# An fp32 transformer kernel: last products of each stage by token tile, feed-forwards with tokens on partitions, norm scale behind the product

**Profile.** The page is one execution under the profiler, slowest core; times in us unless marked ns, Lnnn a source line. Parts: engine busy times, 40 slices in busy tenths (PEclk is TensorE's granted clock), DMA queues, the critical chain, the costliest instruction groups (busy, mean ns, idle before and its releaser), DMA issues.

```text
span 2721.1 us, 42210 instructions
## 1 busy us (share of the span) xinstructions
PE 2470.2 (91%) x17856; PEld 2272.8 (84%) x17856; DVE 1519.8 (56%) x2374; ACT 1207.7 (44%) x2003; POOL 47.3 (2%) x66
## 2 busy tenths in 40 slices
PE   7998899999899879999989979889978997988996
PEld 6998788899899878889979968679967996867995
DVE  4556676555455657655555564655545556465554
ACT  4444454444444535444444443544444444354443
POOL 0000000000000000000000000000000000000000
PEclk9999999999999989999999989799998998979998
DMA  5554244566466423455545622145544552214552
GB/s 222 191 182 134 92 126 149 157 186 187 144 186 182 133 77 125 159 158 186 186 141 186 186 86 93 47 145 186 185 138 137 186 187 74 88 63 150 185 182 83
DMA packets 110205, 400.66 MB, mean 147 GB/s; under 512 B 12224, under 2 KB 12480, under 8 KB 109632
## 3 DMA queue, kind: packets, MB, share of 16 engines
q1 hardware_dynamic: 110016, 397.96, 45.8%
HBM read 396.86 MB, written 1.05 MB: 146 GB/s over the span
## 4 chain that ended last, share of the span: by engine, by line
PE 81%; DVE 12%; ACT 4%; issue 1%; POOL 1%; DMA 0%; SPq 0%; ACTq 0%; DVEq 0%; POOLq 0%
PE ps L278 73%; DVE wlo L270 3%; PE ps L298 2%; ACT whi L263 1%; PE ps L1528 1%; DVE alo L326 1%; DVE ptmp L484 1%; PE ps L977 1%; DVE xs L489 1%; DVE sm L1025 0%; PE ps L942 0%; ACT ptmp L458 0%; DVE cv L2078 0%; ACT ahi L311 0%; PE ps L933 0%
## 5 line engine op out<-in xcount | busy, mean ns | idle before, releaser
L270 DVE TENSOR_TENSOR wlo<-raw,whi 128x1024 fp32r<-128x1024 f32 (+1 forms) x748 | 906.2, 1213 | 814.7 <-ACT whi L263 813.1
L263 ACT CAST whi<-raw 128x1024 fp32r<-128x1024 f32 (+1 forms) x748 | 776.0, 1039 | 767.7 <-PE ps L278 767.7
L278 PE MATMUL ps<-ahi,whi 128*128 128x256 f32 x3584 | 1027.4, 287 | 19.3 <-DVE alo L326 9.6
L278 PE MATMUL ps<-alo,whi 128*128 128x256 f32 x3584 | 1020.0, 285 | 0.0
L278 PE MATMUL ps<-ahi,wlo 128*128 128x256 f32 x3584 | 1019.6, 284 | 0.0
L278 PEld LDWEIGHTS ps<-ahi,whi 128*128 128x128 f32 x3584 | 693.2, 193 | 31.9 <-issue 24.5
L278 PEld LDWEIGHTS ps<-alo,whi 128*128 128x128 f32 x3584 | 693.3, 193 | 7.2 <-issue 0.5
L278 PEld LDWEIGHTS ps<-ahi,wlo 128*128 128x128 f32 x3584 | 693.1, 193 | 0.0
L278 PE MATMUL ps<-whi,yhi 128*128 128x512 f32 (+1 forms) x852 | 340.0, 399 | 19.5 <-DVE ylo L407 18.4
L278 PE MATMUL ps<-wlo,yhi 128*128 128x512 f32 (+1 forms) x852 | 338.7, 398 | 0.0
L278 PE MATMUL ps<-whi,ylo 128*128 128x512 f32 (+1 forms) x852 | 335.6, 394 | 0.0
(11 more groups left out here) (362 smaller groups left out, 2021.0 us busy)
## 6 DMA issues: line engine op xcount, KB each, us to landing
raw<-stream SPq DMA_DIRECT2D x718, 512.0 KB, 3.5
raw<-stream SPq DMA_DIRECT2D x16, 388.0 KB, 3.0
bcb<-bcs SPq DMA_DIRECT2D x9, 512.0 KB, 3.3
raw<-stream SPq DMA_DIRECT2D x8, 416.0 KB, 3.1
raw<-stream SPq DMA_DIRECT2D x4, 384.0 KB, 3.0
cst<-consts SPq DMA_DIRECT2D x1, 1328.0 KB, 7.6
msc<-misc SPq DMA_DIRECT2D x1, 1160.0 KB, 12.7
xs<-xin SPq DMA_DIRECT2D x1, 1024.0 KB, 4.8
```

The lines of the kernel that those rows point to most:

```text
L263: act.do.copy(whi[:, n % NSP, 0:w], raw[:, n % NRAW, 0:w]).then_inc(*rounded(n))
L270: dve.do.tensor_tensor(wlo[:, n % NSP, 0:w], raw[:, n % NRAW, 0:w], whi[:, n % NSP, 0:w].bitcast(F), ALU.subtract).then_inc(*rest(n))
L278: m = pe.do.matmul(o, a, b, start=(first and q == 0), stop=(last and q == n - 1))
```

**Timings so far.**

- time, median of 3 runs: 2726.82 us (2725.99 to 2728.32)
- the profiled execution: 2722.4 us, span 2721.1 us
- TensorE busy: 2470.2 us (91%)
- VectorE busy: 1519.8 us (56%)
- ScalarE busy: 1207.7 us (44%)
- DMA: 400.66 MB, mean 147 GB/s
- chain that ended last: TensorE 81%, VectorE 12%, ScalarE 4%

**Computes.**

```python
D_MODEL, SEQ, DEPTH, D_FF = 1024, 256, 2, 2816

def rmsnorm(x, g):
    return x * lax.rsqrt(jnp.mean(x * x, axis=-1, keepdims=True) + EPS) * g
def swiglu(x, w_gate, w_up, w_down):
    return (jax.nn.silu(x @ w_gate) * (x @ w_up)) @ w_down

def first_block(x, ...):
    h = x
    for l in range(DEPTH):
        h = h + 0.5 * swiglu(rmsnorm(h, ffn1_norm[l]), ...)
        z = rmsnorm(h, mix_norm[l]) @ w_in[l]
        ...
        h = h + merged @ w_out[l]
        h = h + 0.5 * swiglu(rmsnorm(h, ffn2_norm[l]), ...)
    return rmsnorm(h, final_norm)

def second_block(x, p, ...):
    for l in range(DEPTH):
        x = x + 0.5 * rms_norm(swiglu_2(rms_norm(x, ln_ffn1_pre[l]), ...), ln_ffn1_post[l])
        mix = token_mixing(rms_norm(x, ln_mix_pre[l]), ...)
        x = x + rms_norm(mix, ln_mix_post[l])
        x = x + 0.5 * rms_norm(swiglu_2(rms_norm(x, ln_ffn2_pre[l]), ...), ln_ffn2_post[l])
        gate = jax.nn.sigmoid(rms_norm(x, ln_ple_pre[l]) @ w_ple_gate[l])
        x = x + rms_norm(gate * (p[l] @ w_ple_proj[l]), ln_ple_post[l])
    return x
```

**Patch.**

- **FFN.** Gate and up come out with tokens on partitions: activations stationary, 512 weight columns moving (256 of gate, 256 of up), in 11 steps of two hidden blocks. The hidden tile is transposed on TensorE (4 transposes of 128x128 for each step) and split from PSUM.
- **Norm.** FFNs and `ple` transpose the raw stream; `rstd` is applied behind the product, as the scale of SiLU and Sigmoid and in the product with the up half. The mixers scale the stream (`xn`) ahead of plain transposes. Squares are taken by half tiles, with the factor 1/1024 inside.
- **Stage ends.** Three or four last blocks are held (`HELD`); their products for tile 0 end first, half by half, and those of tile 1 follow, half by half, with a signal after each half. Post-norm, add and next norm go by these signals. The first step of the next stage does tile 0 before tile 1; so do the first projection of `mix1` and half of the gate of `ple`, whose `p` projection now lies between the gate's halves. The output projections of the mixers (`pe_out`) end the same way.
- Two small VectorE steps of the post-norm are folded into others, and the beats are laid out anew over all stages.

The core of the diff; removed lines (their functions stand above) and the lines that only yield beats are left out.

```diff
+    HELD = {"ffn1": 3, "ffn2": 3, "mix1": 4, "ffn1_2": 4, "ffn2_2": 4, "mix2": 4, "ple": 4}
+    START = {"mix1": 3.3, "mix2": 11.1, "ple": 2.0}
+    GU = 2.72
+    STEP = 4 * GU + 2 * GU + 0.45
...
     def pe_norm(s):
         for i in range(2):
+            for hf in range(2):
+                if scaled(s):
+                    src = xn
+                    pe.wait_ge(*((norm_act if hf else norm_dve), s, i))
+                else:
+                    src = xs
+                    wait_x(pe, s, i, hf)
+                wait_banks(s, i, hf)
+                for c in range(4):
+                    o = 512 * hf + 128 * c
+                    m = pe.do.transpose(ps[:, 2 * i + hf, 128 * c:128 * c + 128], src[:, i, o:o + 128], ident)
+                m.then_inc(*turned(s, i, hf))
...
     def act_norm(s, part, l):
         for i in range(2):
+            for hf in range(2):
+                act.wait_ge(turned, s, i, hf)
+                for c in range(4 * hf, 4 * hf + 4):
+                    act.do.mul(ahi[:, c, 128 * i:128 * i + 128], ps[:, 2 * i + hf, 128 * (c % 4):128 * (c % 4) + 128],
+                               vc(GAIN[part], l, c)).then_inc(*a_hi(s, i, c))
+    def act_square(s):
+        for i in range(2):
+            for hf in range(2):
+                wait_x(act, s, i, hf)
+                h = slice(512 * hf, 512 * hf + 512)
+                act.do.activation(nsq[:, i, h], xs[:, i, h], ACT.Square, scale=1 / 32,
+                                  accum_out=stat[:, 2 * i + hf:2 * i + hf + 1]).then_inc(*square(s, i, hf))
+            if scaled(s):
+                act.wait_ge(rstd, s, i)
+                act.do.mul(xn[:, i, 512:1024], xs[:, i, 512:1024], stat[:, 6 + i:7 + i]).then_inc(*norm_act(s, i))
...
+    def dve_square(s):
+        for i in range(2):
+            dve.wait_ge(square, s, i, 1)
+            dve.do.scalar_tensor_tensor(stat[:, 4 + i:5 + i], stat[:, 2 * i:2 * i + 1], EPS, stat[:, 2 * i + 1:2 * i + 2],
+                                        ALU.add, ALU.add).then_inc(*variance(s, i))
+            if scaled(s):
+                dve.wait_ge(rstd, s, i)
+                dve.do.tensor_scalar(xn[:, i, 0:512], xs[:, i, 0:512], stat[:, 6 + i:7 + i], None,
+                                     ALU.mult).then_inc(*norm_dve(s, i))
     def pool_norm(s):
         for i in range(2):
             gp.wait_ge(variance, s, i)
+            gp.do.tensor_tensor(stat[:, 6 + i:7 + i], stat[:, 4 + i:5 + i], cc("mhalf")[:, 0:1],
                                 ALU.pow).then_inc(*rstd(s, i))
+    def pe_last(s, t, acc, h, take, wait_y, lh, begun):
+        def mm(k, i, hf):
+            return gemm(ps[:, acc + 2 * i + hf, :], [(lh(k, i), at2(held[k][1], ALL, 0, slice(512 * hf, 512 * hf + 512)))],
+                        k == 0 and not begun, k == h - 1)
+        held = []
+        for k in range(h):
+            held.append(take(k))
+            pe.wait_ge(rest, held[k][0])
+            wait_y(k)
+            if k < h - 2:
+                mm(k, 0, 0)
+                mm(k, 0, 1)
+        for hf in range(2):
+            mm(h - 2, 0, hf)
+            mm(h - 1, 0, hf).then_inc(*dense(s, "end", 0, hf))
+        t += 1.36 * h
+        for hf in range(2):
+            for k in range(h):
+                m = mm(k, 1, hf)
+                if hf and k < h - 1:
+                    m.then_inc(*dense(s, "held", k))
+                    freed(held[k][0], t + 0.68 * (h + k + 1), dense, s, "held", k)
+            m.then_inc(*dense(s, "end", 1, hf))
+        freed(held[h - 1][0], t + 1.36 * h, dense, s, "end", 1, 1)
...
     def pe_ffn(s, part, l):
+        h = HELD[part]
+        def half(q, r, i, w):
+            n = 2 * q + i
+            if n >= 3 and r == 0:
+                pe.wait_ge(hidden, s, n - 3)
+            for k in range(2):
+                if q == 0:
+                    pe.wait_ge(a_lo, s, i, max(2 * r + k, 3))
+                m = gemm(ps[:, n % 3, :], [(at2(act_pair, ALL, 2 * r + k, slice(128 * i, 128 * i + 128)),
+                                            at2(w, ALL, k, ALL))], r + k == 0, r + k == 4)
+            return m
+        def take(q, r):
+            n, w = piece(part + "_gu", l, (2 * r, 512 * q), 512, 2)
             pe.wait_ge(rest, n)
+            return n, w
+        def down(j, t):
+            n, w = piece(WEIGHT[part], l, j, 1024, 1)
+            pe.wait_ge(rest, n)
+            pe.wait_ge(h_lo, s, j // 2)
+            for i in range(2):
+                for hf in range(2):
+                    m = gemm(ps[:, 4 + 2 * i + hf, :], [(at2(y_pair, ALL, j % 4, slice(128 * i, 128 * i + 128)),
+                                                         at2(w, ALL, 0, slice(512 * hf, 512 * hf + 512)))], j == 0, False)
+            m.then_inc(*dense(s, "d", j))
+            freed(n, t + GU, dense, s, "d", j)
+        t = step_beat(s, 0)
+        held = []
+        for r in range(4):
+            held.append(take(0, r))
+            m = half(0, r, 0, held[r][1])
+        m.then_inc(*dense(s, "gu", 0, 0))
+        for r in range(4):
+            half(0, r, 1, held[r][1]).then_inc(*dense(s, "gu", 0, 1) if r == 3 else dense(s, "g", 0, r))
+            freed(held[r][0], t + GU / 2 * (5 + r), dense, s, *(("gu", 0, 1) if r == 3 else ("g", 0, r)))
+        for q in range(1, 11):
+            t = step_beat(s, q) - (2 * GU if q == 1 else 0)
+            for r in range(4):
+                n, w = take(q, r)
+                m = half(q, r, 0, w)
+                if r == 3:
+                    m.then_inc(*dense(s, "gu", q, 0))
+                half(q, r, 1, w).then_inc(*dense(s, "gu", q, 1) if r == 3 else dense(s, "g", q, r))
+                freed(n, t + GU * (r + 1), dense, s, *(("gu", q, 1) if r == 3 else ("g", q, r)))
+            for j in (2 * q - 2, 2 * q - 1):
+                if j < NFF - h:
+                    down(j, t + GU * (4 + j % 2))
+        t = step_beat(s, 10) + 4 * GU + GU * (4 - h) + 0.45
+        def wait_y(k):
+            pe.wait_ge(h_lo, s, (NFF - h + k) // 2)
+        yield from pe_last(s, t, 4, h, lambda k: piece(WEIGHT[part], l, NFF - h + k, 1024, 1), wait_y,
+                           lambda k, i: at2(y_pair, ALL, (NFF - h + k) % 4, slice(128 * i, 128 * i + 128)), True)
...
+    def pe_hidden(s):
+        for q in range(11):
+            pe.wait_ge(hidden, s, 2 * q + 1)
+            if q:
+                pe.wait_ge(h_lo, s, q - 1)
+            else:
+                pe.wait_ge(a_lo, s, 1, 7)
+            for k in range(2):
+                for i in range(2):
+                    o = 256 * k + 128 * i
+                    m = pe.do.transpose(ps[:, 3, o:o + 128], hid[:, (2 * q + i) % 4, 128 * k:128 * k + 128], ident)
+            m.then_inc(*dense(s, "turn", q))
     def act_ffn(s):
+        for q in range(11):
+            for i in range(2):
+                n = 2 * q + i
+                act.wait_ge(dense, s, "gu", q, i)
+                if q == 0:
+                    act.wait_ge(rstd, s, i)
+                if q >= 2:
+                    act.wait_ge(hidden, s, n - 4)
+                act.do.activation(sil[:, n % 4, :], ps[:, n % 3, 0:256], ACT.Silu,
+                                  scale=stat[:, 6 + i:7 + i]).then_inc(*silu(s, n))
+            act.wait_ge(dense, s, "turn", q)
+            if q >= 2:
+                act.wait_ge(dense, s, "d", 2 * q - 3)
+            y = 2 * q % 4
+            act.do.copy(yhi[:, y:y + 2, :], ps[:, 3, :].rearrange("p (k t) -> p k t", k=2)).then_inc(*h_hi(s, q))
+    def end_gu(s, q, i):
+        t = step_beat(s, q) + 4 * GU
+        return t - (2 * GU if i == 0 else 0) if q == 0 else t - (2 * GU if q == 1 else 0) - (GU / 2 if i == 0 else 0)
     def dve_ffn(s):
+        for q in range(11):
+            for i in range(2):
+                n = 2 * q + i
+                dve.wait_ge(silu, s, n)
+                if q >= 2:
+                    dve.wait_ge(dense, s, "turn", q - 2)
+                dve.do.scalar_tensor_tensor(hid[:, n % 4, :], ps[:, n % 3, 256:512], stat[:, 6 + i:7 + i],
+                                            sil[:, n % 4, :], ALU.mult, ALU.mult).then_inc(*hidden(s, n))
+            dve.wait_ge(h_hi, s, q)
+            y = 2 * q % 4
+            dve.do.tensor_tensor(ylo[:, y:y + 2, :], ps[:, 3, :].rearrange("p (k t) -> p k t", k=2),
+                                 yhi[:, y:y + 2, :].bitcast(F), ALU.subtract).then_inc(*h_lo(s, q))
...
+    def act_post(s, half, source, wait_source):
+        for i in range(2):
             for hf in range(2):
+                wait_source(act, i, hf)
                 act.do.activation(ptmp[:, i, 512 * hf:512 * hf + 512], source(i, hf), ACT.Square,
+                                  scale=1 / 16 if half else 1 / 32,
+                                  accum_out=stat[:, 8 + 2 * i + hf:9 + 2 * i + hf]).then_inc(*post_act(s, i, hf))
...
     def pe_ple(s, l):
+        t = end_tile(s) + START["ple"]
+        held = []
+        def gate(c, i):
+            for hf in range(2):
```

(195 more changed lines are left out.)

336 lines of the change are left out of this document (154 added, 182 removed).

**Forecast.** TensorE, busy for 91% of the span, was taken to bound the kernel. With FFN bodies even, boundaries giving 60 and 85 us and start and end 5 us, the sum was -150 us: 2577 us, range 2535 to 2640.

**Outcome.** The kernel now needs 3.2% less time.

The changed kernel takes 2637.69 us (median of 4 runs, 2636.56 to 2639.11) against 2726.4 us before: 88.7 us less, ratio 0.9675, 95% interval 0.9658 to 0.9691. The page of the profiled execution: its span, the busy times and instructions of the engines, and the chain by engine.

The account below looks back on a forecast made before the run.

Parts of the forecast that it names:

- Step 1: In each FFN body: 528 wide products instead of 1056 narrow save 5.8 us, 44 added transposes cost 5.4 us; even.
- Step 2: Between the stages: shorter waits give the whole gain, 60 us and 85 us, with 5 us from start and end.
- the six borders of the first block: Boundaries in or behind the first block: 14.5 us becomes 4 us, 10 us less each, 60 us.
- the seven of the second block and the end: Seven other boundaries: 5 us left, 11 before the second mixer, 85 us less; start and end together 5 us.
- the start: Start of the kernel: counted together with its end as 5 us less.
- Step 3: At stage ends: tile 0 ends while tile 1's products run, three or four last blocks kept; no separate size.
- Step 4: At FFNs and gate: the raw stream leaves no variance ahead of their transposes; no separate size.
- Step 5: In FFN steps: late VectorE and ScalarE work stalls each 2 us, 176 us over 88, about 2750 us; slower 0.03.

**Why the prediction was right on the sign and too large in its sum.**

**The outcome and its main cause.** The kernel went from 2726.4 to 2637.7 us. Most of the gain comes from the FFNs and the gate being fed with the raw stream, and from the FFNs having tokens on partitions, so that TensorE starts a stage on tile 0 with no variance ahead of it. With the stream scaled ahead for all stages 43.6 us of the gain were lost (2681.3 us). With both tiles required before an FFN's first product it was 33 us (2670.9 us). With the FFNs put back to hidden units on partitions and scaled ahead, all of it was lost (2745.1 us), although the new stage ends stayed. These prices overlap and don't add up to 88.7 us. The plain transposes (39.8 us of busy time on TensorE, where the products with a diagonal had 77.9 us) and the two folded VectorE steps stayed in every run, so what they are worth is not shown.

**The forecast** was 2577 us, 150 us less, all of it from the borders between stages. Measured: 88.7 us less. The direction was right, and the time lies just inside the upper end of the range (2640 us). That it lies inside is luck: the borders fell far short, and 21 us came from the FFN bodies, which were held to give nothing. Without them the time would have been about 2659 us.

**Step 1, the FFN bodies come out even (cheaper wide products, paid back by the new transposes): missed by 2.6 us each.** The transposes were priced well (0.12 us forecast, 0.47 us for four measured). The wide products were priced at 0.229 us, and twelve of them took 2.72 us, 0.227 us each, while 256 columns cost 0.120 us: two narrow products cost 13 ns more than one wide one, 7 us for the 528 pairs of an FFN, where 5.8 us were forecast. The Trainium skill, page "TensorE: Matmul & The Clock Gate", section "Wait — 56ns, not 53.3ns?", gives a distance of N/2.4 GHz plus 2.5 ns between starts, 215.7 ns at 512 columns; this trace shows 227 ns, which with the 120 ns at 256 columns makes a fixed part of about 13 ns, so the measurement decides.

**Step 2, the borders give 150 us: this is the term that failed.** They gave 84 - 21 = 63 us between the profiled spans: the six borders of the first block some 27 of 60 us, the seven of the second block and the end some 33 of 85, the start 4 of 5. The term that was mis-sized is the time left without a product at each border, 4 us in the first block and 5 us behind it (11 before the second mixer). It had no part for what ScalarE and VectorE have to do in that time, the splits of the weight blocks above all. One slip of the sum adds to it: the border from a post-normed FFN to the second mixer had 18.7 us without a product, so a residue of 11 us gives 8 us there, and 12 were counted at each of the two. It became 17.0 us. TensorE's last product ahead of it before the change and its first one behind it, then the chain there after the change:

```profile
1573.67 0.39 PE L278 MATMUL ps<-whi,ylo 128*128 128x512 f32 x1
...
1592.55 0.36 PE L278 MATMUL ps<-ahi,whi 128*128 128x256 f32 x1 [2.27 <-DVE alo L326]
```

```profile
1533.53 0.72 ACT nsq L392 x2
1534.24 0.94 ACT whi L259
...
1535.21 1.22 DVE wlo L266
1536.44 0.08 DVE stat L414
...
1538.62 1.13 PE ps L367 x4
...
1544.99 1.13 PE ps L367 x4
...
1547.31 2.17 DVE alo L406 x8
```

TensorE's last product is over at 1532.7. Tile 0's variance (`stat`) starts at 1536.44, behind the rounding and the remainder of weight blocks. From the transposes of tile 0 to the first product it is another 11.0 us (1538.62 to 1549.62), the norm of one tile and then of the other.

With the splits of the 48 blocks that follow the held ones cut down to 8 of 1024 columns, the kernel took 2589.7 us, 48 us less, where the forecast missed by 61 (2637.7 less 2577). Of the 48 us some 21 are TensorE's busy time (2426.3 against 2405.1 us for the same 13760 records, mean granted clock 0.958 against 0.969): after a wait its next products ran at the lower clock, and the prediction priced no such thing. The border before the second mixer still had 12.9 us without a product in that kernel, 11.2 of them from the first transposes on, so there the splits explain some 4 us and the rest is the chain of the norm itself. With these splits moved behind the small steps the kernel took 2636.7 us, so this other order did not help; a better one was not looked for.

**Step 3, the gain by ending tile 0 while tile 1's products run: wrong as the kernel stands.** With the held blocks taken block by block for both tiles, the kernel took 2633.1 us, no more than with the change. The mechanism exists: with the splits out, tile-wise ends were 27 us faster than block-wise ones (2589.7 against 2616.4 us). But a held block is freed only when tile 1 is done with it. There are four slots and three or four of them are held, so the splits of the next blocks all fall into the border. There they cost 48 us; with block-wise ends they cost 17 us.

**Step 4, the raw feed takes the variance out of the path: right,** and worth 43.6 us when it alone was undone, though in the sum it had no term of its own.

**Step 5, the way to a slower kernel** was a stall of 2 us in every FFN step. It did not come: behind the first step, the steps follow each other at 16.79 us, which is their own products and transposes. The first transposes of some FFNs wait for the hidden tile, by 0.7 us (at 1763.97).

**The mixers of the first block** were to be 10 us shorter each, border included. They took 548.1 us before and 545.7 us after, for two. In them TensorE sat idle for 6.5 us less (58.83 before, 52.35 after) but was busy for 4.1 us more, at a slightly lower granted clock. The first of the two, before and after:

```profile
227.38:499.40 272.02, 243.85 (x1718) 226.21 (x1719) 179.96 (x344) 128.02 (x271) 9.10 (x8) 0.96 0.42 129
```

```profile
213.19:486.40 273.21, 246.17 (x1707) 227.04 (x1708) 178.04 (x352) 127.85 (x282) 7.50 (x7) 0.95 0.39 123
```

These are a stretch and its length, then the busy times (us) of TensorE, its weight loads, VectorE, ScalarE and GpSimd, then the granted clock (0.96 and 0.95 of full speed; in the second mixer 0.96 and 0.94) and DMA. Busy time of TensorE rises by 2.3 us here, though fewer transposes are in it. No run took this apart, and it is left open how much of the missing gain it holds.

**What to carry to other kernels.**

To shorten a border between stages, let the next stage's first products need only one tile, and move scales behind the product; with both undone all the gain was lost here, and undoing the new order of the stage ends lost nothing. When buffers are held to end one tile early, ask when they come free and what must run before they can be used again: here that work, on ScalarE and VectorE, cost 48 us where it costs 17 without the early end, and the difference took back the 27 us that the early end was worth. A border that is priced by the critical engine's waits alone is priced too low; add up what each helper engine has to do between the last product and the next one, and what the first products cost at the clock that they get after the wait.

**What the runs showed of the hardware.**

With 128-row fp32r operands a product of 512 columns took 0.227 us from start to start at full granted clock, and one of 256 columns 0.120 us, so two narrow products took 13 ns more than one wide one. Behind a wait of 2.73 us seven products of 512 columns took 0.43 us each, at a mean granted clock of 0.53 of full speed (1746.06 to 1749.44), and behind one of 0.40 us the clock stayed at 1.00 (484.03 to 485.92, in the kernel with the splits cut down). Four fp32 transposes of 128x128 took 0.47 us of TensorE's time between such products. Transposing both tiles by products with a diagonal matrix gave two records for each 128x128 square and 77.9 us of busy time in the kernel, plain transposes one record and 39.8 us. Loading a function table took ScalarE 1.28 us (at 1967.78, ahead of the gate's sigmoid), and it stands in the fixed order beside the steps of the border. These came without an experiment of their own.
